# Products of the per-layer embedding's projection, made during attention and kept in memory

### What is the reference?

```python
y_a = mla_branch(z_mla, ...)     # causal attention in blocks of 128 queries, 8 heads
y_b = rwkv7_branch(z_rwkv, ...)  # a recurrence over the sequence
gate_a, gate_b = jnp.split(jax.nn.sigmoid(z_gate), 2, axis=-1)
x = x + (gate_a * y_a + gate_b * y_b) @ w_out[i]
h = rmsnorm_2(x, g_ffn[i])
x = x + jnp.square(jax.nn.relu(h @ w_ffn_up[i])) @ w_ffn_down[i]
ple_gate = jax.nn.sigmoid(rmsnorm_2(x, g_ple[i]) @ w_ple_gate[i])
x = x + ple_gate * (p[i] @ w_ple_proj[i])      # p[i]: 1024 x 256, w_ple_proj[i]: 256 x 1024
return rmsnorm_2(x, g_final)
```

### Which lines change?

The last stage no longer makes the projection's products. From unit step 36 on, 16 jobs (two sequence halves, eight column tiles) take two steps each: at each step TensorE makes one of the job's two matmuls, behind the unit's scores, into a bank of the scores' group. ScalarE copies a job's bank to memory two steps later, behind that step's exponentials, and the copy is stored to DRAM. The operands are loaded over parts of the queries and values that are no longer read. The last stage loads the products back, four tiles at a time, and VectorE multiplies by them from SBUF.

```diff
@@ -360,6 +360,7 @@
         self.sq_n, self.bonus_n, self.gate_n = (at(s, n, [P, NPAIR, L // 4]) for s, n in (
             (56, "sq_n"), (58, "bonus_n"), (68, "gate_n")))
         self.prob = [at(s, "prob", [P, L]) for s in (60, 64, 66)]
+        self.proj_out = [at(s, "proj_out", [P, HALF]) for s in (65, 67, 87)]
         self.o_spread, self.o_over = (at(62 + i, n, [P, 512]) for i, n in enumerate(("o_spread", "o_over")))
         self.rec = [at(70 + 4 * i, "record", [P, NPAIR, 8, C]) for i in range(3)]
         self.probT = [at(82 + 2 * i, "probT", [P, SJ, P]) for i in range(4)]
@@ -399,7 +400,7 @@
 
         self.sq2, self.acc2 = [at(95 + 2 * i, "sq", [P, L]) for i in range(2)], at(99, "sq_sum", [P, L])
         self.rs_b = at(60, "rs", [P, L])
-        self.pT, self.w_proj = (at(78 + 4 * i, n, [P, 2, L]) for i, n in enumerate(("pT", "w_proj")))
+        self.proj_in = [at(78 + 4 * i, "proj_in", [P, 4, HALF]) for i in range(2)]
         self.ple_tmp = [at(s, "ple_tmp", [P, HALF]) for s in (48, 49, 50, 51)]
         self.w_ple = self.weights_at(((40, 44), (87, 91), (32, 36), (52, 56)))
         self.rows_out = [[at(4 * n + 2 * q, "rows_out", [P, HALF]) for q in range(2)] for n in range(SJ)]
@@ -795,6 +796,7 @@
     rope_dram = dram("rope_scratch", [2, P, L])
     h_dram = dram("h_scratch", [P, KD * L])
     lag_dram = dram("lag_scratch", [SH, SG, (2 * SJ - 1) * SH])
+    proj_dram = dram("proj_scratch", [4, P, 4, HALF])
     rec_dram = dram("record_scratch", [P, NPAIR, NC, 8, C])
 
     def z_tile(row, half=None):
@@ -822,7 +824,7 @@
     d_gate, d_bonus = dma_signal("gate_out"), dma_signal("bonus_out")
     d_ar, d_hat, d_score, d_own = (dma_signal(f"{n}_out") for n in ("ar", "b_hat", "scores", "own"))
     d_inv = dma_signal("inv_in")
-    d_nu, d_ple_in, d_r, d_rt = (dma_signal(n) for n in ("n_in", "ple_in", "r_out", "r_turned_out"))
+    d_nu, d_r, d_rt = (dma_signal(n) for n in ("n_in", "r_out", "r_turned_out"))
     d_rin, d_rec = dma_signal("r_in"), [dma_signal(f"record_in{i}") for i in range(3)]
     d_gn, d_gin = dma_signal("gn_in"), [dma_signal(f"gate_in{i}") for i in range(6)]
     d_cq, d_ckv, d_rt_in, d_kpe, d_causal = (dma_signal(n) for n in ("latent_q_in", "latent_kv_in", "rope_in",
@@ -3315,7 +3317,12 @@
         first = i // 2 + 1 if i > 3 else i + 1
         return range(first) if odd else range(first, i + 1)
 
-    def attention(softmax, values, turn, weigh, over, spread, turn_over, scale, split, split_w, behind=0):
+    PROJ_FIRST = 36
+    proj_jobs = [(half, i) for half in range(2) for i in range(KD)]
+    w_proj = lambda k, i: qT[:, 4 * k + i // 2, 768 + i % 2 * P:768 + i % 2 * P + P]
+    pT = lambda k, half: v_tok[:, 6 - 2 * half + k, :]
+
+    def attention(softmax, values, turn, weigh, over, spread, turn_over, scale, split, split_w, proj, behind=0):
 
 
 
@@ -3329,6 +3336,9 @@
                 over(done, blocks[done])
             if n < len(units):
                 softmax(n, *units[n])
+            job, k = divmod(n - PROJ_FIRST, 2)
+            if job >= 0:
+                proj(job, k)
             if n == 1:
                 values()
             if 0 <= n - TURN < len(units):
@@ -3419,7 +3429,18 @@
                 last = t.transpose(ps[:, m * P:(m + 1) * P], mem.o_spread[:, m * P:(m + 1) * P], ident[:])
             last.then_inc(*T.up("over", i))
 
-        yield from attention(softmax, values, turn, weigh, idle, idle, turn_over, idle, idle, idle)
+        def proj(job, k):
+            if job >= len(proj_jobs):
+                return
+            half, i = proj_jobs[job]
+            if k == 0 and i == 0:
+                t.wait_ge(*d_moving[half].of("pT", half))
+            ps = psum.tile("proj", half, i) if k else tile_of(t, "scores", "proj", half, i)
+            last = t.matmul(ps[:], w_proj(k, i), pT(k, half), start=k == 0, stop=k == 1)
+            if k == 1:
+                last.then_inc(*T.up("proj", half, i))
+
+        yield from attention(softmax, values, turn, weigh, idle, idle, turn_over, idle, idle, idle, proj)
 
     def att_scalar(s):
         T, V, A = Sa.T, Sa.V, Sa.A
@@ -3496,7 +3517,18 @@
             hi, raw = (wt_o.view(w, 0)[:, k, :] for w in (wt_o.hi, wt_o.raw))
             s.activation(hi, raw, ACT.Copy).then_inc(*wt_o.hi_done.up("quarter", k))
 
-        yield from attention(softmax, idle, turn, idle, idle, spread, turn_over, idle, split, split_w)
+        def proj(job, k):
+            if k or not 0 < job <= len(proj_jobs):
+                return
+            half, i = proj_jobs[job - 1]
+            s.wait_ge(*T.of("proj", half, i))
+            if job > 3:
+                s.wait_ge(*d_pair[(job - 1) % 3].of("proj", job - 4))
+            s.activation(mem.proj_out[(job - 1) % 3][:], psum.tile("proj", half, i)[:], ACT.Copy).then_inc(
+                *A.up("proj", job - 1))
+            psum.drained(A, "proj", half, i)
+
+        yield from attention(softmax, idle, turn, idle, idle, spread, turn_over, idle, split, split_w, proj)
 
     def att_vector(v):
         T, V, A = Sa.T, Sa.V, Sa.A
@@ -3562,7 +3594,7 @@
             hi, raw, lo = (wt_o.view(w, 0)[:, k, :] for w in (wt_o.hi, wt_o.raw, wt_o.lo))
             tt(v, lo, raw, hi, ALU.subtract).then_inc(*wt_o.lo_done.up(*((0,) if k == 3 else ())))
 
-        yield from attention(softmax, values, turn, idle, over, idle, idle, scale, split, split_w, 1)
+        yield from attention(softmax, values, turn, idle, over, idle, idle, scale, split, split_w, idle, 1)
 
 
 
@@ -3593,12 +3625,30 @@
                 norm(g, j)
             yield
 
+    def load_pT(q, half):
+        for k in range(2):
+            q.dma_start(pT(k, half), a["l_pT"][k * P:(k + 1) * P, hs(half)]).then_inc(*d_moving[half].up("pT", half, by=16))
+
+    def store_proj(q, job):
+        half, i = proj_jobs[job]
+        q.wait_ge(*Sa.A.of("proj", job))
+        q.dma_start(proj_dram[2 * half + i // 4, :, i % 4, :], mem.proj_out[job % 3][:]).then_inc(
+            *d_pair[job % 3].up("proj", job, by=16))
+
+    PROJ_STORED = 4
+
     def scan_sync(q):
         def scan(c, k):
             if k == 0 and 1 <= c <= NC - 3:
                 q.wait_ge(*Sn.V.of("yu", c - 1))
                 q.wait_ge(*Sn.G.of("decayed", c - 1))
                 load_record(q, c + 2)
+            if (c, k) == (9, 0):
+                q.wait_ge(*Sa.T.of("value", 31))
+                load_pT(q, 1)
+            job, late = divmod(3 * c + k - 34, 4)
+            if late == 0 and 0 <= job < PROJ_STORED:
+                store_proj(q, job)
 
         def norm(g, j):
             if j:
@@ -3614,6 +3664,12 @@
 
         q.wait_ge(*Si.T.of("ends", NPAIR - 1))
         load_record(q, 2)
+        q.wait_ge(*Sa.T.of("value", 15))
+        for k in range(2):
+            q.dma_start(qT[:, 4 * k:4 * k + 4, 768:L],
+                        a["w_ple_proj_2"][0][k * P:(k + 1) * P, :].rearrange("p (h c) -> p h c", h=4)).then_inc(
+                *d_moving[0].up("pT", 0, by=16))
+        load_pT(q, 0)
         yield from recurrence((), idle, scan, norm)
 
     def scan_tensor(t):
@@ -3842,6 +3898,8 @@
     def mix2_sync(q):
         after(q, Sn, So)
         wt_o.load(q, 1)
+        for job in range(PROJ_STORED, len(proj_jobs)):
+            store_proj(q, job)
         after(q, Sa)
 
         def load_gate(n):
@@ -3857,6 +3915,8 @@
         wt_o.load(q, 2)
         for n in range(4):
             load_gate(n)
+        for d in d_pair:
+            q.wait_ge(*d.total())
         wt_o.load(q, 3)
         for n in range(4, 12):
             load_gate(n)
@@ -4072,12 +4132,17 @@
 
         return {5: (0, 1), 6: (2, 3)}.get(m, ())
 
+    def load_proj(q, four):
+        q.dma_start(mem.proj_in[four % 2][:], proj_dram[four]).then_inc(*d_out[2 + four % 2].up("proj", four, by=16))
+
     def ple_sync(q):
         q.wait_ge(*S2.T.of("down", LAST))
-        q.dma_start(mem.pT[:], a["l_pT"].rearrange("(k p) t -> p k t", p=P)).then_inc(*d_ple_in.up(by=16))
-        q.dma_start(mem.w_proj[:], a["w_ple_proj_2"][0].rearrange("(k p) c -> p k c", p=P)).then_inc(
-            *d_ple_in.up(by=16))
+        load_proj(q, 0)
         wt_p.load(q, 4)
+        load_proj(q, 1)
+        for four in range(2):
+            q.wait_ge(*Sp.V.of("h", 0, 4 * four + 3))
+            load_proj(q, 2 + four)
         for n in range(SJ):
             for part, e in enumerate((Sp.V, Sp.A)):
                 q.wait_ge(*e.of("row", n))
@@ -4108,13 +4173,6 @@
                     if k == KD - 1:
                         last.then_inc(*T.up("ple", half, i))
 
-        def proj(half, i):
-            ps = tile_of(t, "all", "proj", half, i)
-            for k in range(2):
-                last = t.matmul(ps[:], mem.w_proj[:, k, i * P:(i + 1) * P], mem.pT[:, k, hs(half)], start=k == 0,
-                                stop=k == 1)
-            last.then_inc(*T.up("proj", half, i))
-
         def turn(n, part):
 
             ps = tile_of(t, "all", "row", n, part)
@@ -4141,11 +4199,8 @@
                     turn(n, part)
```

(9 more changed lines are left out.)

### What does the profiler show before the change?

The page is one execution under the profiler, slowest core; times in us unless marked ns, Lnnn a source line. Parts: engine busy times, 40 slices in busy tenths (PEclk is TensorE's granted clock), DMA queues, the critical chain, the costliest instruction groups (busy, mean ns, idle before and its releaser), DMA issues.

```text
span 2729.5 us, 37650 instructions
## 1 busy us (share of the span) xinstructions
PE 2636.0 (97%) x15032; PEld 2135.5 (78%) x15032; DVE 1794.0 (66%) x2289; ACT 989.4 (36%) x1356; POOL 404.1 (15%) x345
## 2 busy tenths in 40 slices
PE   7989999999999999999999899899999999999998
PEld 6777888888887888877777577678888888888876
DVE  7895786777666665446454856654589887765554
ACT  5353433333333421035344543332343233333422
POOL 2001122222200010000002602304112221000211
PEclk9999999999999999999999999989999999999999
DMA  5332223233487523245558134344234447985401
GB/s 194 52 112 100 78 97 105 97 108 116 165 324 283 158 93 118 85 151 159 155 158 228 34 96 154 109 162 143 89 115 149 153 156 286 330 325 206 150 35 62
DMA packets 302444, 401.93 MB, mean 147 GB/s; under 512 B 66016, under 2 KB 180576, under 8 KB 299968
## 3 DMA queue, kind: packets, MB, share of 16 engines
q1 hardware_dynamic: 302272, 399.53, 43.2%
HBM read 278.51 MB, written 121.21 MB: 146 GB/s over the span
## 4 chain that ended last, share of the span: by engine, by line
PE 84%; DVE 6%; ACT 2%; issue 2%; DMA 1%; POOL 1%; SPq 0%; DVEq 0%; ACTq 0%; POOLq 0%
PE bank L938 8%; PE bank L941 8%; PE bank L939 8%; PE bank L915 6%; PE bank L916 6%; PE bank L917 6%; PE bank L2024 6%; PE bank L2025 6%; PE bank L2026 6%; PE bank L2645 2%; PE bank L3380 2%; PE bank L2646 2%; PE bank L2647 2%; PE bank L3410 1%; PE bank L3647 1%
## 5 line engine op out<-in xcount | busy, mean ns | idle before, releaser
L938 PE MATMUL bank<-hi,hi 128*128 128x512 f32 x1008 | 393.0, 390 | 2.2 <-ACT kept L2080 1.4
L183 DVE TENSOR_TENSOR w_lo<-w_raw,w_hi 128x2048 fp32r<-128x2048 f32 (+4 forms) x123 | 258.1, 2112 | 150.9 <-ACT w_hi L481 92.6
L2024 PE MATMUL bank<-w_hi,w_hi 128*128 128x512 f32 x756 | 295.1, 390 | 2.0 <-DVE w_lo L183 2.0
L2025 PE MATMUL bank<-w_lo,w_hi 128*128 128x512 f32 x756 | 294.7, 390 | 0.0
L2026 PE MATMUL bank<-w_hi,w_lo 128*128 128x512 f32 x756 | 294.7, 390 | 0.0
L915 PE MATMUL bank<-op_hi,w_hi 128*128 128x512 f32 x608 | 238.4, 392 | 0.0
L916 PE MATMUL bank<-op_lo,w_hi 128*128 128x512 f32 x608 | 237.3, 390 | 0.0
L917 PE MATMUL bank<-op_hi,w_lo 128*128 128x512 f32 x608 | 237.1, 390 | 0.0
L939 PE MATMUL bank<-block_lo,hi 128*128 128x512 f32 x576 | 224.1, 389 | 0.0
L941 PE MATMUL bank<-hi,block_lo 128*128 128x512 f32 x576 | 224.1, 389 | 0.0
L938 PEld LDWEIGHTS bank<-hi,hi 128*128 128x128 f32 x1008 | 189.4, 188 | 43.2 <-ACT kept L2080 2.2
(11 more groups left out here) (523 smaller groups left out, 5501.1 us busy)
## 6 DMA issues: line engine op xcount, KB each, us to landing
f_scratch<-f_out SPq DMA_DIRECT2D x189, 256.0 KB, 2.0
w_raw<-f_scratch SPq DMA_DIRECT2D x42, 1024.0 KB, 9.5
w_raw<-in_w_ffn_down SPq DMA_DIRECT2D x28, 1024.0 KB, 5.8
record<-record_scratch SPq DMA_DIRECT2D x16, 1024.0 KB, 5.3
block<-in_w_ffn_up SPq DMA_DIRECT2D x16, 1024.0 KB, 5.4
w_raw<-in_w_down SPq DMA_DIRECT2D x14, 1024.0 KB, 5.5
w_raw<-in_w_in SPq DMA_DIRECT2D x13, 1024.0 KB, 6.0
block<-in_w_gate SPq DMA_DIRECT2D x11, 1024.0 KB, 5.3
```

The source lines that it names most:

```text
L183: return e.tensor_tensor(out, x, y, op)
L938: t.matmul(ps[:], w.hi(q, n)[:, j, :], x.hi(i, n)[:, j, :], start=start, stop=False, skip_group_check=more)
L2024: t.matmul(ps[:], ws[0][:, j, wc], xs[0][:, j, :], start=start, stop=False, skip_group_check=more)
L2025: t.matmul(ps[:], ws[0][:, j, wc], xs[1][:, j, :], start=False, stop=False, skip_group_check=more)
```

### How long did it take before?

| what | before |
|---|---|
| time, median of 3 (lowest to highest) | 2729.81 us (2728.67 to 2729.96) |
| span of the profiled execution | 2729.5 us |
| TensorE matmuls busy | 2636.0 us (97%) |
| VectorE busy | 1794.0 us (66%) |
| ScalarE busy | 989.4 us (36%) |
| GpSimd busy | 404.1 us (15%) |
| TensorE's share of the chain that ended last | 84% |

### What was predicted before the run?

TensorE was taken to bound both places: attention grows by 27.5 + 26 - 16.4 = 37 us, the end gains 24.5 us, net 12.5 us slower. Forecast 2742 us, range 2720 to 2757 us.

### Did it help?

Change in run time: +0.96%.

| | before | with the change |
|---|---|---|
| time, median (lowest to highest) | 2729.24 us (2726.87 to 2729.96), 4 runs | 2754.67 us (2753.42 to 2760.68), 4 runs |
| ratio to before, 95% interval | | 1.0096 (1.0083 to 1.0108) |
| span of the profiled execution | 2729.5 us | 2758.9 us |

The account below looks back on a forecast made before the run.

Parts of the forecast that it names:

- The last stage loses 27.5 us of matmuls and gives 3 us back, so it gains 24.5 us.: Last stage: 27.5 us of projection matmuls leave the chain, an estimated 3 us returns as TensorE waiting; gain 24.5 us.
- The wait that was foreseen, for VectorE's split of the next weights: Last stage, first group: TensorE waits because VectorE splits the next weights only behind that group's work; estimated 3 us.
- Thirteen waits of about 2 us, 26 us.: Attention's second half: every second unit TensorE waits about 2 us for ScalarE's copy of the job before; 26 us.
- With the stores and reloads of the products off the path: Storing the products to DRAM and loading them back was taken to add nothing to the forecast time.
- All 16.4 us of TensorE's idle time are used up.: Attention from 1700 to 1795 us: the added work fills all 16.4 us in which TensorE idles.
- The matmuls cost 27.5 us in attention, as in the last stage.: Attention's second half: the moved matmuls add the same 27.5 us that they took in the last stage.
- The way in which the time would have ended on the other side: Attention: most waits fall into existing waiting; with 8 us left, about 2724 us; chance 0.20 for faster by over 0.2%.

### Why was the prediction right about the way and wrong about the size?

The prediction forecast a kernel 12.5 us slower, and it became 25.4 us slower (2729.2 to 2754.7 us, medians). The main cause of the slowdown is a PSUM bank that comes back too soon. Three banks serve the scores and the projection in turn; with one score bank per unit and one projection bank per two units, the projection's jobs all get the same bank. A job's first matmul must then wait until ScalarE has copied the job before out of it, and that copy stood behind the exponential of scores that TensorE had only just made. The trace shows 13 such waits, 28.9 us in all, on TensorE, which bounds the stage. Moving only that copy one step earlier cut them to 8.5 us and brought the kernel from 2754.7 to 2724.0 us.

The Trainium skill's page "Perfetto Trace Analysis" says under "Matmuls" that independent groups should rotate through different PSUM banks, so that one's evacuation overlaps the next one's matmuls. No run here gave the jobs different banks. On the overlap the runs agree: on the same bank, with the copy late, 28.9 us of waits; on the same bank, with the copy early enough to overlap, 8.5 us.

Point by point, where "the stretch" is attention from the scores behind which the first product is made to the first matmul behind attention:

- *The last stage loses 27.5 us of matmuls and gives 3 us back, so it gains 24.5 us.* The stage got 21.3 us shorter. The wait that was foreseen, for VectorE's split of the next weights, came and took 3.3 us. What was not in the sum is the clock after it: the granted clock was 0.51 for 6 us, in which 14 matmuls took 0.43 instead of 0.23 us, 2.8 us. The wait and the clock together are 6.1 us, and 27.5 - 6.1 = 21.4. The stages between attention and the last one were 2.8 us shorter, so that all behind attention was 24.1 us shorter. That this meets the 24.5 is luck; why these 2.8 us went was not tried.
- *Thirteen waits of about 2 us, 26 us.* Right: 13 waits, 28.9 us. The surplus is one wait of 4.9 us. ScalarE's copy there waited for a store, which SyncE issued only behind the recurrence's end and the load of the output weights; with three buffers for the copies, a store that comes late holds a copy, and the copy holds the bank. "With the stores and reloads of the products off the path" was wrong by this wait: with three stores moved ahead of both the longest wait fell to 2.5 us.
- *All 16.4 us of TensorE's idle time are used up.* Nearly: 31.5 us idle less 28.9 us of new waits leaves 2.6 us of the old.
- *The matmuls cost 27.5 us in attention, as in the last stage.* This is the step that failed, a term that was mis-sized: TensorE's busy time in the stretch grew by 35.9 us (77.0 to 112.9). A matmul by itself was hardly dearer than in the last stage, 0.91 against 0.86 us on the chain that ended last. But six of the 32 took 1.62 to 2.08 us, 6.2 us more than six at 0.91, in stretches with a granted clock of 0.50 to 0.61, and five of the six stood right behind a wait. The sum counted the waits by their length alone and priced the matmuls at the last stage's full clock. With copy and stores both earlier, 3.1 us of waits were left, one matmul on the chain took 1.81 us and the others 0.86 to 1.13, and busy time grew by 25.3 us, less than the forecast 27.5. So the 8.4 us between 35.9 and 27.5 went with the waits. What makes the clock fall behind one wait and not behind another stays open.

So in the stretch busy time rose by 35.9 instead of 27.5 us and idle time by 15.2 instead of 26 - 16.4 = 9.6 us: it grew by 51.1 us and not by 37. Another 3.6 us of the difference between the traces lie in attention ahead of the first product. They belong to that one execution, the longest of its four, as far as the runs show: it took 190.2 us there, the kernel before 186.7 us, and four variants of the change that run the same programs up to there took 185.6 to 187.0 us.

On the clock behind such waits, the Trainium skill's page "TensorE: Matmul & The Clock Gate" tells under "A second HAM failure mode: psum-queue depth-cycling" of a kernel in which cycling through PSUM banks left TensorE short idle times between groups of matmuls, so that its clock went to and fro between two levels and throughput fell. The rows here agree in part: 0.50 right behind waits of 2.20 and 4.94 us, but of two waits of 1.84 us one was followed by a matmul of 2.08 us and the other by one of 1.13 us. The mean of the stretch was 0.92 before and 0.91 with the change; with nearly all of the waits gone it rose to 0.98.

The way in which the time would have ended on the other side, most of the waits falling into time in which attention waits anyway, did not come about with the change as it was. Taken away by other means, the waits do leave a faster kernel. With the copy one step earlier 8.5 us of them were left and it took 2724.0 us, where the prediction had about 2724 us for 8 us left; with three stores ahead of the weights' load as well it took 2719.0 us, 0.37% less than before.

### What carries over to other kernels?

When a new user joins a ring of banks, write out the ring for two rounds and ask for each bank who frees it, and where that copy stands in its engine's program: a copy that stands behind work on what TensorE has only just made closes a loop of four engine steps, about 2 us each time here. Do not price a wait on a full engine by its length alone: the moved matmuls took 0.91 us each at full clock, nearly their old 0.86, but six of 32 took 1.62 to 2.08 us, nearly all of them behind waits. And a copy's buffer is freed by its store, so a store that is issued behind unrelated work reaches back to the matmul. When two traces are compared, let the windows begin and end at the same instructions: windows at the same distance from a stage's start can hold different work.

### What did the runs show of the hardware?

A wait of 3.3 us in an otherwise full last stage was followed by 6 us at a granted clock of 0.51, so it cost nearly as much again (2.8 us) as it lasted. In attention, taking waits away made the instructions themselves faster: with copy and stores earlier, TensorE's busy time from the first of the moved products to the end of attention fell from 112.9 to 102.3 us on the same instructions (993 and 991 in the traces), at a granted clock of 0.98 instead of 0.91. And two waits of the same length, 1.84 us, were followed by the same matmul once in 1.13 and once in 2.08 us.
